# Overflow rows of an expert pair moved to the end of its step, and a weight slot handed back at the next pair's first product

## The chip, the cores and the metric

One core of one Trainium2 chip runs the kernel in one launch, all numbers in float32. The metric is the device time of a run in microseconds. The kernel is written engine by engine: PE (TensorE), ACT (ScalarE), DVE (VectorE), POOL (GpSimd) and SP (SyncE, which here issues DMAs) each have a program of their own, and only semaphores order one against another.

## The reference

One step of a small diffusion backbone over 128 context tokens and 256 latent tokens, width 1024, two layers. Layer 0 mixes tokens by grouped-query attention, layer 1 by a Hyena long convolution, whose filters are made from a small network. Each layer then applies a mixture of 32 experts: a token takes the best of 4 groups, then the best 2 of the group's 8 experts.

```
t = modulate(rmsnorm(x), shift, scale)                 # 384 tokens x 1024
combine = weights of the 2 chosen experts, 0 for the others
act = silu(t @ w_gate[e]) * (t @ w_up[e]) * combine[e] # 256 wide, per expert e
x = x + gate * sum over e of act @ w_down[e]
```

Inputs beside it are adaLN vectors, cached keys and values; outputs are both token sets after a last norm, and the context's keys and values.

## The kernel before

The experts of a layer are taken in 16 pairs (`PAIRS`). A pair's rows stand in a table of windows: 64 rows of its first expert and 64 of its second make one window of 128 rows, half of PE's columns each. A pair's first window is always worked through. A pair with an expert of more than 64 rows has further windows, the overflow rows. Their number depends on the data: `cumx` holds running counts, and every engine reads two of them (`value_load`) and runs a loop over `lo` to `hi` inside an `If` (the function `extra(q)` of each engine).

A step `q` of the first window goes so. PE multiplies the gathered, transposed rows `GT` with the pair's gate and up weights (`gate_up`, product at L849, bank 2). ACT takes the silu (L1230), DVE the product with up and the routing weight (L1655), PE transposes it (`turn_act`, L855), DVE copies it (L1658), PE multiplies with the down weights (`down`, L863, banks 4 and 5), and ACT (L1238) and DVE (L1667) copy the halves of `Y`. POOL writes the rows to memory by an indirect DMA (`scatter`, L1811). Between these, PE transposes the next pair's rows into banks 0 and 1 (`gathered(q + 1, half)`), which POOL fetched by an indirect DMA (`gather`, L1806), and ACT and DVE copy them into `GT` (L1207, L1627). In layer 0, PE, ACT, DVE and POOL also make layer 1's filters, an eighth every two steps: `taps` in odd steps, `spectra` and `sizes` in even ones, `decay(f)` on ACT after an even step's copy of `Y`. A decay needs filter inputs from memory (`load_filter`); it stands ahead of the next step's silu in ACT's program.

`extra(q)` stood at the head of step `q`, ahead of the first window's own products: PE waited for the gate and up weights, read the counts, and for an overflow window waited for the down weights and the previous pair's `Y` too, transposed `Gx`, and went through the same chain (L881, L1217, L1219, L1640, L1643, L1222, L1646). The chain of one window is serial: no other PE work stands beside it. POOL's `second(q)` fetches the pair's first overflow rows into `Gx` ahead of time, whether or not there are any.

Weights have two slots of the buffer `ring`, for even and odd pairs, with 2048 KB each of gate, up and down weights. SP issues all of it in one program order (`moe_loads`): for pair `q` it waited until pair `q - 2` had finished its gate and up products (`gu_mm`), issued gate and up, waited for that pair's down products (`dn_mm`), issued down, and behind each odd pair the filter inputs. All these DMAs go through one queue, which the 16 DMA engines serve in order. At the end of layer 0 the same slots take layer 1's projection weights (`load_win`) under the same waits.

Of the kernel before, what the change touches and what calls it, by code (L numbers as in the profile page):

```python
# [26 lines left out]
P = 128  # L27
# [4 lines left out]
TC = T // P  # L32
GRID_W = 64
DEPTH = 2
HD = 64
# [23 lines left out]
PER_LAYER = dict(  # L59
    logit_mm=1, htok_mm=6, htok_set=6, mask_set=1, place_mm=1, cum_set=1, tab_in=16, lg_set=TC, onehot=2,  # L60
    gt_mm=2 * PAIRS, gta_set=PAIRS, gtb_set=PAIRS, gu_mm=PAIRS, silu=PAIRS, act_set=PAIRS, at_mm=PAIRS, at_set=PAIRS,
# [88 lines left out]
def build(nc, a):  # L150

    ctx = ExitStack()
    with ctx:
# [253 lines left out]
        def moe_loads(sp, l):  # L407
            S_, B_ = sem, lambda name: l * PER_LAYER[name]
            sp.wait_ge(S_("htok_set"), B_("htok_set") + 2 * TC)
            sp.dma_start(hD.rearrange("(c p) d -> p c d", p=P), hTok).then_inc(S_("h_out"), 16)  # L410
            if l == 0:
                sp.wait_ge(sem("sq_mm"), SQ_BASE[2])
                load_filter(sp, 0)
            for q in range(2, PAIRS):
                sp.wait_ge(S_("gu_mm"), B_("gu_mm") + q - 1)
                load_gu(sp, l, q)
                sp.wait_ge(S_("dn_mm"), B_("dn_mm") + 2 * (q - 1))
                load_dn(sp, l, q)
                if l == 0 and q % 2 == 1:
                    load_filter(sp, q // 2)  # L420
# [26 lines left out]
        def _(sp):  # L447
# [22 lines left out]
            for b in range(2):  # L470
                for g in range(2):
                    sp.dma_start(wo[b * HD:(b + 1) * HD, 4 * g:4 * g + 4, :], wo_v[b, :, g]).then_inc(sem("wo_in"), 16)
            sp.wait_ge(sem("v_done"), TC)
            sp.dma_start(a["out_3"][0, 0].rearrange("h s d -> s h d"), V[:, 0, :].rearrange("p (h d) -> p h d", h=NKV))\
                .then_inc(sem("kv_out"), 16)
            sp.wait_ge(sem("ktok_done"), 1)
            sp.dma_start(a["out_2"][0, 0].rearrange("h s d -> s h d"), ktok.rearrange("p (h d) -> p h d", h=NKV))\
                .then_inc(sem("kv_out"), 16)
            for h in range(17, 2 * NADA):
# [11 lines left out]

            sp.wait_ge(sem("gu_mm"), PAIRS - 1)
            for n in (0, 1):
                load_win(sp, n)
            sp.wait_ge(sem("dn_mm"), 2 * (PAIRS - 1))
            load_win(sp, 2)
            load_rows(sp, 0)
            sp.wait_ge(sem("gu_mm"), PAIRS)
            for n in (3, 4):
                load_win(sp, n)  # L500
            sp.wait_ge(sem("dn_mm"), 2 * PAIRS)
            load_win(sp, 5)

# [4 lines left out]
            sp.wait_ge(sem("zf_mm"), 6)  # L508
            sp.dma_start(wout, a["hy_w_out"][0].rearrange("(k p) n -> p k n", p=P)).then_inc(sem("wout_in"), 16)
            sp.wait_ge(sem("cprod"), 6)  # L510
# [14 lines left out]
            sp.wait_ge(sem("y_out"), 16 * TC)  # L525
            sp.wait_ge(sem("kv_out"), 32)


        @block.tensor
        def _(pe):  # L530
# [246 lines left out]

            pe.wait_ge(sem("wo_in"), 64)
            pe.wait_ge(sem("oT_set"), KD)
# [9 lines left out]
            def moe(l, n_norm):  # L789
# [54 lines left out]

                def gate_up(gt, s, done):
                    gu = slot_gu(s)
                    for k in range(KD):
                        for j in range(2):
                            last = mm(bank[2][WIN * j:WIN * (j + 1), :], gt[:, k, WIN * j:WIN * (j + 1)], gu[:, :, j, k, :],  # L849
                                      start=(k == 0), stop=(k == KD - 1))  # L850
                    last.then_inc(done, 1)

# [14 lines left out]
                def extra(q):  # L867
                    s = q % 2
                    apart(pe)
                    lo = pe.value_load(cumx[0:1, q:q + 1], min_val=0, max_val=2 * PAIRS)  # L870
                    hi = pe.value_load(cumx[0:1, q + 1:q + 2], min_val=0, max_val=2 * PAIRS)
                    with pe.If(hi > lo):
                        if q >= 1:
                            pe.wait_ge(S_("y_set"), B_("y_set") + 2 * q)
                        pe.wait_ge(sem(f"dn_in_{s}"), B_("dn_in") + 16 * (q // 2 + 1))
                        pe.wait_ge(S_("xnext_in"), 16 * (l * PAIRS + q + 1))
                        apart(pe)
                        with pe.Fori(lo, hi) as x:
                            pe.wait_ge(S_("xgath"), 16 * (x + 1))
                            for k in range(KD):  # L880
                                last = tr(bank[k // 4][:, k % 4 * P:(k % 4 + 1) * P], Gx[:, k * P:(k + 1) * P], ident)  # L881
                            last.then_inc(S_("xgt_mm"), 1)
                            pe.wait_ge(S_("xgt_set"), 2 * (x + 1))
                            gate_up(GTx, s, S_("xgu_mm"))
                            pe.wait_ge(S_("xact_set"), x + 1)
                            turn_act(S_("xat_mm"))
                            pe.wait_ge(S_("xat_set"), x + 1)
                            down(s, 4, S_("xdn_mm"))
                            pe.wait_ge(S_("xy_set"), 2 * (x + 1))
# [8 lines left out]
                for q in range(PAIRS):  # L898
# [3 lines left out]
                    if q >= 1:  # L902
                        pe.wait_ge(S_("act_set"), B_("act_set") + q)
                    extra(q)
                    gate_up(GT, s, S_("gu_mm"))
                    if q + 1 < PAIRS:
# [19 lines left out]
                    if l == 0 and q % 2 == 0 and q >= 2:  # L926
                        spectra(q // 2 - 1, 2)
                        sizes(q // 2 - 1)
                if l == 0:
                    for part in range(3):  # L930
                        spectra(NF - 1, part)
                    sizes(NF - 1)
# [73 lines left out]
            for o in range(2):  # L1006
# [6 lines left out]
                for k in range(KD):  # L1013
# [13 lines left out]
                    last.then_inc(sem("inv_mm"), 1)  # L1027
            pe.wait_ge(sem("wout_in"), 16)
            pe.wait_ge(sem("gated"), 4 * KD)
# [32 lines left out]
        def _(act):  # L1062
# [107 lines left out]
            def probT_copy(j):  # L1170
                act.wait_ge(sem("probT_mm"), j + 1)
                if j == 2:
                    act.wait_ge(sem("kv_out"), 32)
# [13 lines left out]
            def moe(l, n_norm):  # L1187
# [38 lines left out]
                for q in range(PAIRS):  # L1226
                    s = q % 2
                    extra(q)
                    act.wait_ge(S_("gu_mm"), B_("gu_mm") + q + 1)
# [6 lines left out]
                    if q >= 2:  # L1236
                        act.wait_ge(S_(f"scat{s}_"), B_(f"scat{s}_") + 16 * (q // 2))
                    fn(Y[:, s, 0:HALF], bank[4][:, :], ACT.Copy).then_inc(S_("y_set"), 1)  # L1238
                    if l == 0 and q % 2 == 0:
                        decay(q // 2)  # L1240
                        if q >= 2:
                            store_spectra(q // 2 - 1)
# [39 lines left out]
        def _(dve):  # L1282
# [198 lines left out]
            def probT_copy(j):  # L1481
                dve.wait_ge(sem("probT_mm"), j + 1)
                if j == 2:
                    dve.wait_ge(sem("kv_out"), 32)
# [133 lines left out]
            def moe(l, n_norm):  # L1618
# [32 lines left out]
                for q in range(PAIRS):  # L1651
                    s = q % 2
                    extra(q)
                    dve.wait_ge(S_("silu"), B_("silu") + q + 1)
# [10 lines left out]
                    if q >= 2:  # L1665
                        dve.wait_ge(S_(f"scat{s}_"), B_(f"scat{s}_") + 16 * (q // 2))
                    v.tensor_copy(Y[:, s, HALF:D], bank[5][:, :]).then_inc(S_("y_set"), 1)  # L1667
                    if l == 0 and q % 2 == 1:
                        tap_decay(q // 2, 2)
                        tap_sums(q // 2)  # L1670
# [110 lines left out]
        def _(pool):  # L1781
# [5 lines left out]
            def moe(l):  # L1787
# [64 lines left out]
                for q in range(PAIRS):  # L1852
                    extra(q)
                    if q + 1 < PAIRS:
                        second(q + 1)
                    apart(pool)
                    if q >= 1:
# [3 lines left out]
                    if 1 <= q and q + 3 < PAIRS:  # L1861
                        pool.wait_ge(S_("gt_mm"), B_("gt_mm") + 2 * (q + 2))
                        gather(q + 3)
                scatter(PAIRS - 1)
                if l == 0:
# [79 lines left out]
```

## Time and profile before

| | us |
|---|---|
| three runs | 1273.57, 1274.27, 1279.06 (median 1274.27) |
| the profiled execution | 1280.37, its span 1278.5 |
| layer 0's expert steps, first product to last down products | 314.9 to 626.5 |
| layer 1's expert steps | 969.8 (overflow window) to 1239 |

The three runs are of the kernel without a profile; the rows below all come from the profiled execution, so sums are made against its own time. Where matmuls follow each other without a pause, a step's PE time can be read as a window of the table by stage.

### The profile page before, as it was taken

What the parts mean: (1) busy time and instruction counts of PE and PEld (TensorE: products, weight loads), DVE (VectorE), ACT (ScalarE), POOL (GpSimd) and SP (SyncE); (2) the same over time, 40 slices, a digit from 0 to 9 for tenths busy, and PEclk for the clock granted to TensorE, in tenths of its full rate; (3) what the DMA queues carried; (4) which work ended last, traced back from release to release, by engine and by line L of the source; (5) the groups of instructions that cost most, each with busy time, mean ns of one, the idle gap of its engine ahead of it and who ended that gap; (6) DMA issues with size and microseconds to landing.
All of it is one profiled execution on the core that took longest, in us unless ns stands there. A gap on an engine that the chain in (4) does not pass through costs nothing.

```text
span 1278.5 us, 14637 instructions
## 1 busy us (share of the span) xinstructions
PE 1089.1 (85%) x5429; PEld 574.4 (45%) x5429; DVE 476.8 (37%) x1014; ACT 257.0 (20%) x498; POOL 185.4 (15%) x209
## 2 busy tenths in 40 slices
PE   5799888987999789999879999989765988878864
PEld 3344555555444234443345565658662422222223
DVE  3355556234233113332263336784540111111116
ACT  2211334022333123223231110000221000000001
POOL 1020000002322023221100002130011222222100
PEclk8899989986999899999889999999967989889997
DMA  9996985532899569999870200505320899999943
GB/s 351 404 322 264 251 294 225 227 132 70 313 395 401 228 238 356 398 406 410 305 286 1 99 1 0 230 1 198 154 94 20 325 413 413 413 412 407 407 161 129
DMA packets 94241, 324.54 MB, mean 254 GB/s; under 512 B 17647, under 2 KB 33423, under 8 KB 77380
## 3 DMA queue, kind: packets, MB, share of 16 engines
q1 hardware_dynamic: 71936, 303.49, 61.3%
q0 software_dynamic: 15504, 13.37, 3.4%
q10 hardware_dynamic: 6708, 6.45, 1.4%
q8 instruction: 58, 0.95, 0.3%
q14 instruction: 35, 0.29, 0.1%
HBM read 333.22 MB, written 30.11 MB: 284 GB/s over the span
## 4 chain that ended last, share of the span: by engine, by line
PE 63%; DMA 19%; DVE 7%; issue 4%; ACT 3%; SPq 3%; POOL 0%; ACTq 0%; another core or an unknown queue 0%; POOLq 0%; DVEq 0%
PE bank L849 15%; DMA ring<-in_moe_w_up 10%; PE bank L997 10%; PE bank L863 6%; PE bank L668 3%; PE bank L1036 3%; PE bank L784 3%; DMA ring<-in_w_ada 3%; DMA hT<-in_hy_log_decay 3%; PE bank L564 3%; PE bank L599 2%; PE bank L1025 2%; PE bank L983 2%; DMA ring<-in_moe_w_down 2%; PE bank L796 2%
## 5 line engine op out<-in xcount | busy, mean ns | idle before, releaser
L849 PE MATMUL bank<-ring,work 128*64 128x512 f32 x1120 | 267.5, 633 | 44.3 <-issue 38.2
L849 PEld LDWEIGHTS bank<-ring,work 128*64 128x64 f32 x1120 | 82.5, 145 | 220.6 <-issue 216.4
L863 PE MATMUL bank<-ring,work 128*64 128x512 f32 x560 | 129.4, 604 | 4.3 <-DVE work L1643 1.5
L997 PE MATMUL bank<-hT,ring 128*128 128x384 f32 x384 | 128.0, 494 | 5.3 <-ACT hT L1134 5.3
L1655 DVE SCALAR_TENSOR_TENSOR work<-bank,work 128x256 f32<-128x256 f32 x32 | 15.5, 484 | 261.3 <-ACT work L1230 248.6
L997 PEld LDWEIGHTS bank<-hT,ring 128*128 128x128 f32 x384 | 74.0, 194 | 58.0 <-issue 9.7
L863 PEld LDWEIGHTS bank<-ring,work 128*64 128x64 f32 x560 | 37.5, 138 | 74.1 <-issue 63.4
L1230 ACT ACTIVATE work<-bank 128x256 f32<-128x256 f32 x32 | 12.3, 383 | 249.8 <-PE bank L849 249.8
L1667 DVE COPY work<-bank 128x512 f32<-128x512 f32 x32 | 22.1, 692 | 106.8 <-PE bank L863 106.8
L1806 POOL DMA_INDIRECT work<-token_vectors,work x28 | 28.7, 1026 | 199.6 <-PE bank L832 185.7
L564 PE MATMUL bank<-ring,condS 128*32 128x256 f32 x768 | 48.6, 408 | 10.0 <-DVE ada L1334 5.5
L1811 POOL DMA_INDIRECT expert_rows<-work x32 | 32.0, 1000 | 114.9 <-DVE work L1667 113.0
L599 PE MATMUL bank<-hT,const 128*128 128x256 f32 x160 | 43.8, 409 | 4.6 <-DVE hT L1365 4.6
L1036 PE MATMUL bank<-work,ring 128*128 128x128 f32 (+1 forms) x256 | 42.2, 327 | 1.7 <-DVE work L1757 1.7
L668 PE MATMUL bank<-hT,ring 128*64 128x384 f32 x256 | 43.0, 489 | 0.0
L784 PE MATMUL bank<-work,ring 128*128 128x384 f32 x128 | 41.5, 487 | 0.7 <-DVE work L1499 0.7
L1270 ACT ACTIVATE work<-bank,pc 128x128 f32<-128x128 f32 (+1 forms) x48 | 17.6, 418 | 119.8 <-PE bank L997 119.8
L1238 ACT ACTIVATE work<-bank 128x512 f32<-128x512 f32 x32 | 19.1, 598 | 111.5 <-PE bank L863 111.5
L1036 PEld LDWEIGHTS bank<-work,ring 128*128 128x128 f32 x256 | 38.4, 190 | 5.5 <-issue 2.1
L1729 DVE TENSOR_SCALAR work<-work,pc 128x385 f32<-128x385 f32 x24 | 11.5, 480 | 76.6 <-ACT work L1270 76.6
L1125 ACT ACTIVATE sq<-xT 128x384 f32<-128x384 f32 x38 | 19.7, 522 | 100.9 <-DVE xT L1421 59.2
L564 PEld LDWEIGHTS bank<-ring,condS 128*32 128x32 f32 x768 | 24.8, 116 | 33.4 <-DVE ada L1334 9.0
(269 smaller groups left out, 1481.5 us busy)
## 6 DMA issues: line engine op xcount, KB each, us to landing
ring<-in_moe_w_gate SPq DMA_DIRECT2D x32, 2048.0 KB
ring<-in_moe_w_up SPq DMA_DIRECT2D x32, 2048.0 KB
ring<-in_moe_w_down SPq DMA_DIRECT2D x32, 2048.0 KB
ring<-in_w_ada SPq DMA_DIRECT2D x24, 2048.0 KB, 12.5
ring<-in_hy_w_in SPq DMA_DIRECT2D x6, 2048.0 KB, 20.4
filter_spectra<-work ACTq DMA_DIRECT2D x8, 768.0 KB
work<-expert_rows SPq DMA_DIRECT2D x16, 384.0 KB, 6.7
ring<-filter_spectra SPq DMA_DIRECT2D x2, 3072.0 KB, 12.1
```

The lines of the kernel that those rows point to most:

```text
L564: last = mm(ada_bank(t)[32 * j:32 * j + 32, 0:256], condS[:, 4 * hk + k, :], w[:, k, 256 * j:256 * j + 256], start=(hk == 0 and k == 0), s ...
L599: last = mm(dst, m[:, off:off + P], smdf[:, part if part < 2 else r, c, :], start=(j == 0), stop=(j == len(ops) - 1))
L668: last = mm(bank[m % 2][b * HD:(b + 1) * HD, 0:T], wq[:, k, h * HD:(h + 1) * HD], hT[:, k, :], start=(k == 0), stop=(k == KD - 1))
L784: last = mm(bank[m % 2][:, 0:T], wo[:, k, m * P:(m + 1) * P], oT[:, k, :], start=(k == 0), stop=(k == KD - 1))
L796: last = mm(bank[c][:, 0:NG + NE], hT[:, k, c * P:(c + 1) * P], rout[:, l, k, :], start=(k == 0), stop=(k == KD - 1))
L849: last = mm(bank[2][WIN * j:WIN * (j + 1), :], gt[:, k, WIN * j:WIN * (j + 1)], gu[:, :, j, k, :], start=(k == 0), stop=(k == KD - 1))
L863: last = mm(bank[b + hf][WIN * j:WIN * (j + 1), :], AT[:, k, WIN * j:WIN * (j + 1)], dn[:, j, k, hf * HALF:(hf + 1) * HALF], start=(k == 0 ...
L983: last = mm(b[:, :], m[:, off:off + P], ztok[o][:, c, hf * HALF:(hf + 1) * HALF], start=(j == 0), stop=(j == len(ops) - 1))
L997: last = mm(bank[n % 2][:, 0:T], w[:, k, (n % 4) * P:(n % 4 + 1) * P], hT[:, k, :], start=(k == 0), stop=(k == KD - 1))
L1036: last = mm(bank[4 + m % 2][:, lo:hi], wout[:, k, m * P:(m + 1) * P], st[:, 2, k, a0:a1], start=(k == 0), stop=(k == KD - 1))
L1806: ind(out=G[:, q % 2, :], out_offset=None, in_=hD, in_offset=at_rows(tab[:, 4 * q + 1:4 * q + 2]), bounds_check=T - 1, oob_is_err=False).t ...
L1811: ind(out=yD, out_offset=at_rows(tab[:, 4 * q:4 * q + 1]), in_=Y[:, q % 2, :], in_offset=None, bounds_check=2 * T - 1, oob_is_err=False).t ...
```

## The change

Four things, besides semaphores that are merged to make room for a new one (`wo_in` and `wout_in` into `proj_in`, `kv_out` into `y_out`, with the counts of their waits adapted).

1. PE, ACT and DVE call `extra(q)` at the end of step `q`, after the copy of `Y`. PE there waits for the next pair's `GT` copies, since banks 0 and 1 hold them, and for this pair's `Y` ahead of the window's down products; the wait for the down weights is gone.
2. A new semaphore `slot_free` rises at the first product of each pair's gate and up products from pair 1 on, and once more, on a product of one element, at the end of the layer.
3. SP waits for that alone and then issues gate, up and down of pair `q` together.
4. POOL takes `scatter(q - 1)` and `gather(q + 3)` first in its turn, then `extra(q)` and `second(q + 1)`.

```
# SP
-                sp.wait_ge(S_("gu_mm"), B_("gu_mm") + q - 1)
+                sp.wait_ge(S_("slot_free"), B_("slot_free") + q - 1)
                 load_gu(sp, l, q)
-                sp.wait_ge(S_("dn_mm"), B_("dn_mm") + 2 * (q - 1))
                 load_dn(sp, l, q)
...
-            sp.wait_ge(sem("gu_mm"), PAIRS - 1)
-            for n in (0, 1):
+            sp.wait_ge(sem("slot_free"), PAIRS - 1)
+            for n in range(3):
                 load_win(sp, n)
-            sp.wait_ge(sem("dn_mm"), 2 * (PAIRS - 1))
-            load_win(sp, 2)
             load_rows(sp, 0)
-            sp.wait_ge(sem("gu_mm"), PAIRS)
-            for n in (3, 4):
+            sp.wait_ge(sem("slot_free"), PAIRS)
+            for n in range(3, 6):
                 load_win(sp, n)
-            sp.wait_ge(sem("dn_mm"), 2 * PAIRS)
-            load_win(sp, 5)
# PE, gate_up
+                            if begun is not None and k == 0 and j == 0:
+                                last.then_inc(begun, 1)
# PE, extra
                     with pe.If(hi > lo):
-                        if q >= 1:
-                            pe.wait_ge(S_("y_set"), B_("y_set") + 2 * q)
-                        pe.wait_ge(sem(f"dn_in_{s}"), B_("dn_in") + 16 * (q // 2 + 1))
+                        if q + 1 < PAIRS:
+                            copied(q + 1)
...
                             turn_act(S_("xat_mm"))
+                            pe.wait_ge(S_("y_set"), B_("y_set") + 2 * (q + 1))
# PE, steps
-                    extra(q)
-                    gate_up(GT, s, S_("gu_mm"))
+                    gate_up(GT, s, S_("gu_mm"), S_("slot_free") if q >= 1 else None)
...
                         sizes(q // 2 - 1)
+                    extra(q)
+                mm(bank[3][0:1, 0:1], ones[:, 0:1], ones[:, 0:1], start=True, stop=True).then_inc(S_("slot_free"), 1)
# ACT, steps
-                    extra(q)
                     act.wait_ge(S_("gu_mm"), B_("gu_mm") + q + 1)
...
                     fn(Y[:, s, 0:HALF], bank[4][:, :], ACT.Copy).then_inc(S_("y_set"), 1)
+                    extra(q)
# DVE, steps
-                    extra(q)
                     dve.wait_ge(S_("silu"), B_("silu") + q + 1)
...
                     v.tensor_copy(Y[:, s, HALF:D], bank[5][:, :]).then_inc(S_("y_set"), 1)
+                    extra(q)
# POOL, steps
-                    extra(q)
-                    if q + 1 < PAIRS:
-                        second(q + 1)
-                    apart(pool)
                     if q >= 1:
                         scatter(q - 1)
...
                         gather(q + 3)
+                    apart(pool)
+                    extra(q)
+                    if q + 1 < PAIRS:
+                        second(q + 1)
+                    apart(pool)
```

## Rows read from the trace of the kernel before

**Rows 1.** The page: span, the costliest group, one DMA issue line.

```profile
span 1278.5 us, 14637 instructions
...
L849 PE MATMUL bank<-ring,work 128*64 128x512 f32 x1120 | 267.5, 633 | 44.3 <-issue 38.2
...
ring<-in_moe_w_gate SPq DMA_DIRECT2D x32, 2048.0 KB
```

**Rows 2.** Windows: length, then busy time by engine; clock, DMA share, GB/s last.

```profile
core 0: us, PE busy (x) PEld busy (x) DVE busy (x) ACT busy (x) POOL busy (x), PEclk, DMA share, GB/s
325.90:420.08 94.18, 89.36 (x430) 39.61 (x429) 31.24 (x45) 30.78 (x43) 22.85 (x26) 1.00 1.02 394
...
481.60:615.39 133.79, 130.44 (x603) 55.84 (x603) 44.07 (x63) 37.22 (x53) 36.00 (x38) 1.00 1.02 395
996.20:1208.38 212.18, 178.11 (x812) 64.75 (x810) 31.61 (x55) 21.74 (x41) 43.26 (x54) 0.93 1.02 408
...
1047.17:1226.48 179.31, 147.81 (x639) 50.70 (x639) 25.21 (x44) 17.38 (x33) 31.62 (x40) 0.91 1.00 406
```

**Rows 3.** Windows: single steps and overflow windows of layer 0.

```profile
314.90:333.99 19.09, 19.07 (x98) 9.67 (x100) 1.60 (x3) 2.46 (x4) 6.46 (x8) 0.85 0.52 183
333.99:348.71 14.72, 14.64 (x66) 5.30 (x62) 4.18 (x7) 6.04 (x10) 4.44 (x6) 1.00 0.98 378
...
420.41:438.54 18.13, 14.74 (x58) 5.38 (x59) 2.29 (x4) 1.58 (x3) 0.00 (x0) 0.83 0.69 277
...
457.06:473.42 16.36, 12.25 (x60) 4.32 (x60) 2.29 (x4) 3.48 (x6) 0.00 (x0) 1.00 0.60 232
...
488.26:506.85 18.59, 18.59 (x93) 8.95 (x94) 6.44 (x10) 7.24 (x10) 8.66 (x9) 1.00 1.02 380
```

**Rows 4.** Chain of waits: start, length, what ran or was waited for.

```profile
398.21 21.87 DMA ring<-in_moe_w_down
...
596.98 18.41 DMA hT<-in_hy_log_decay
...
621.34 5.15 PE bank L863 x16
...
659.79 90.71 PE bank L997 x272
...
1208.38 1.87 issue
...
1224.65 1.83 issue
```

**Rows 5.** Timeline of PE: start, length; idle time before, and who ended it.

```profile
420.41 1.97 PE L881 MATMUL bank<-const,work 128*128 128x128 f32 x8 [4.91 <-DMA ring<-in_moe_w_down]
...
459.64 7.09 PE L849 MATMUL bank<-ring,work 128*64 128x512 f32 x32 [1.51 <-ACT work L1217]
...
969.78 1.96 PE L881 MATMUL bank<-const,work 128*128 128x128 f32 x8 [17.77 <-DMA work<-token_vectors,curx]
```

**Rows 6.** Timeline of DVE: the copies of pair 0's rows in both layers.

```profile
311.94 0.69 DVE L1627 COPY work<-bank 128x512 f32<-128x512 f32 x1 [3.42 <-remote]
...
952.81 0.69 DVE L1627 COPY work<-bank 128x512 f32<-128x512 f32 x1 [2.03 <-PE bank L825]
```

**Rows 7.** Timeline of SP: issues of gate weights.

```profile
324.85 0.38 SPq L399 DMA_DIRECT2D ring<-in_moe_w_gate  x1
...
480.54 0.37 SPq L399 DMA_DIRECT2D ring<-in_moe_w_gate  x1
...
995.11 0.37 SPq L399 DMA_DIRECT2D ring<-in_moe_w_gate  x1
```

**Rows 8.** Timeline of POOL in layer 1, at the table's landing.

```profile
962.97 1.07 POOL L1806 DMA_INDIRECT work<-token_vectors,work  x1 [3.23 <-DMA work<-slot_table]
```

**Rows 9.** DMA issues: count, size of one, median us to landing.

```profile
out_dram<-work SPq DMA_DIRECT2D x3, 512.0 KB, 2.6
```

More of the change, by code:

```diff
@@ L59 @@
 PER_LAYER = dict(
-    logit_mm=1, htok_mm=6, htok_set=6, mask_set=1, place_mm=1, cum_set=1, tab_in=16, lg_set=TC, onehot=2,
+    slot_free=PAIRS, logit_mm=1, htok_mm=6, htok_set=6, mask_set=1, place_mm=1, cum_set=1, tab_in=16, lg_set=TC, onehot=2,
     gt_mm=2 * PAIRS, gta_set=PAIRS, gtb_set=PAIRS, gu_mm=PAIRS, silu=PAIRS, act_set=PAIRS, at_mm=PAIRS, at_set=PAIRS,
@@ L471, in _ @@
                 for g in range(2):
-                    sp.dma_start(wo[b * HD:(b + 1) * HD, 4 * g:4 * g + 4, :], wo_v[b, :, g]).then_inc(sem("wo_in"), 16)
+                    sp.dma_start(wo[b * HD:(b + 1) * HD, 4 * g:4 * g + 4, :], wo_v[b, :, g]).then_inc(sem("proj_in"), 16)
             sp.wait_ge(sem("v_done"), TC)
             sp.dma_start(a["out_3"][0, 0].rearrange("h s d -> s h d"), V[:, 0, :].rearrange("p (h d) -> p h d", h=NKV))\
-                .then_inc(sem("kv_out"), 16)
+                .then_inc(sem("y_out"), 16)
             sp.wait_ge(sem("ktok_done"), 1)
             sp.dma_start(a["out_2"][0, 0].rearrange("h s d -> s h d"), ktok.rearrange("p (h d) -> p h d", h=NKV))\
-                .then_inc(sem("kv_out"), 16)
+                .then_inc(sem("y_out"), 16)
             for h in range(17, 2 * NADA):
@@ L508, in _ @@
             sp.wait_ge(sem("zf_mm"), 6)
-            sp.dma_start(wout, a["hy_w_out"][0].rearrange("(k p) n -> p k n", p=P)).then_inc(sem("wout_in"), 16)
+            sp.dma_start(wout, a["hy_w_out"][0].rearrange("(k p) n -> p k n", p=P)).then_inc(sem("proj_in"), 16)
             sp.wait_ge(sem("cprod"), 6)
@@ L524, in _ @@
                 sp.dma_start(y_out[c], yout[:, c, :]).then_inc(sem("y_out"), 16)
-            sp.wait_ge(sem("y_out"), 16 * TC)
-            sp.wait_ge(sem("kv_out"), 32)
+            sp.wait_ge(sem("y_out"), 16 * TC + 32)
         @block.tensor
@@ L776, in _ @@
                     prob_tr(2 * c - 1)
-            pe.wait_ge(sem("wo_in"), 64)
+            pe.wait_ge(sem("proj_in"), 64)
             pe.wait_ge(sem("oT_set"), KD)
@@ L843, in gathered, with gate_up @@
                         gather_turn(q, half)
-                def gate_up(gt, s, done):
+                def gate_up(gt, s, done, begun=None):
                     gu = slot_gu(s)
@@ L1027, in _ @@
                     last.then_inc(sem("inv_mm"), 1)
-            pe.wait_ge(sem("wout_in"), 16)
+            pe.wait_ge(sem("proj_in"), 80)
             pe.wait_ge(sem("gated"), 4 * KD)
@@ L1172, in probT_copy @@
                 if j == 2:
-                    act.wait_ge(sem("kv_out"), 32)
+                    act.wait_ge(sem("y_out"), 32)
                     act.wait_ge(sem("tab_clear"), 16 * DEPTH)
@@ L1483, in probT_copy @@
                 if j == 2:
-                    dve.wait_ge(sem("kv_out"), 32)
+                    dve.wait_ge(sem("y_out"), 32)
                     dve.wait_ge(sem("tab_clear"), 16 * DEPTH)
```

## The prediction

> **What bounds the kernel now.** The page first: one core, 1278.5 us, and one group of products far ahead of all others, the experts' gate and up products of L849 [rows 1]. So to the two expert layers, by windows. There the DMA is the full resource: in layer 0 at a share of 1.02 from 325.90 to 420.08 and from 481.60 to 615.39, in layer 1 at 1.02 from 996.20 to 1208.38 and at 1.00 on to 1226.48 [rows 2]. A pair's weights are three loads of 2048 KB [rows 1], 6.3 MB. Layer 1 shows their pace: the eleven pairs from 1047.17 to 1226.48 take 16.3 us each, while PE is busy for 147.81 of 179.31 us, 13.4 a pair [rows 2]. Layer 0's steps are 14.72 and 18.59 us by turns, filter work included [rows 3], 33.3 for two; its DMA also carries filter inputs, spectra and gathers, and is as full. So in a full stretch every landing moves with the moment at which its first load is issued, whatever PE wins meanwhile. The chain of waits says so at the ends: layer 0 leaves over the landing of the last filter inputs, 596.98 + 18.41 = 615.39, and layer 1's last steps start from the ends of weight loads, 1208.38 and 1224.65 [rows 4].
>
> Overflow windows: three are taken, ahead of pairs 6 and 7 of layer 0 (from 420.41 and 457.06) and of pair 0 of layer 1 (from 969.78) [rows 3, 5]. While PE works one through, both slots are full and soon nothing loads: that is where layer 0's two full stretches break.
>
> **The change part by part.** I follow the start of each full stretch.
>
> (a) *The counts.* PE read two counts and branched between the wait for the weights and the first product: 1.87 and 1.83 us in the chain [rows 4]. They now stand behind a step's last products and run while these drain. Pair 0 of layer 0 can start after the copy that ends at 311.94 + 0.69 = 312.6 [rows 6], 0.2 for the wait: 312.8 instead of 314.9 [rows 3], **2.1 earlier**.
>
> (b) *The slot handed back later, layer 0.* Load 2 was issued after pair 0's gate and up products, at 324.85 [rows 7]. Now it goes at the first product of pair 1: 333.99 [rows 3] - 2.1 + 0.6 for a product (633 ns mean [rows 1]) + 0.1 = 332.6. That is 7.7 late, and as the stretch is full its landings move by 7.7. Down weights of pair 6 landed at 398.21 + 21.87 = 420.08 [rows 4], the up weights ahead of them by at least one load, 2.1 MB at 394 GB/s = 5.3 us, so near 414; plus 7.7, and 0.3 for the wait: pair 6 starts at about 422. PE's idle 4.91 us before 420.41, for those down weights [rows 5], go, since the window now follows its pair's down products.
> From there PE's own work: step 18.6, window, step 14.7, window. A window costs 15.6: the second one's 16.36 [rows 3], less 0.8 of the 1.51 us that PE waited for ACT's copy in it [rows 5]; a copy alone takes 0.69, and the rest was ACT's decay, which now comes after the window. The first one's 18.13 was at a granted clock of 0.83, after idling [rows 3]; PE comes busy now. 422 + 64.5 = 486.5 for pair 8, which started at 488.26 [rows 3].
> Load 9 was issued after pair 7's gate and up products, at 480.54 [rows 7]; now at 486.5 + 0.7 = 487.2, **6.7 later**. From there to 615.39 the DMA is full, so the last filter inputs land 6.7 later, and with them ACT's last decay and the down products at 621.34 [rows 4] that wait behind it. Pair 8 starts 1.7 earlier, and that lead is not kept.
> Bounds: if no load holds PE up before pair 6, it starts at 420.41 - 4.91 - 2.1 = 413.4, 8.6 sooner, and the term is -1.9; if both windows cost 18.13, it is +11.8. I take 6.7, since the windows up to 420.08 are full.
>
> (c) *Layer 1.* Pair 0 waited, with its window first, until 969.78 for the window's gather, PE idle for 17.77 us [rows 5]. Its own rows were copied by 952.81 + 0.69 = 953.5 [rows 6]: it now starts at 953.7. Its DVE product needs the slot table, which POOL has at 962.97 [rows 8], before the ten microseconds of first products end. With layer 0's first step of 19.1 [rows 3] it is done at 972.8, when the gather is in. Window 15.6: pair 1 at 988.4, load 2 issued at 989.1 instead of 995.11 [rows 7], **6.0 earlier**. The DMA is full from there, so the last up weights land 6.0 earlier, and the 1.83 of counts between landing and product go: **-7.8**. Bounds: the first step had a granted clock of 0.85 [rows 3]; at full clock it is 2.9 shorter, -10.7. If the last step meets a slow clock, as the first window did (18.13 against 15.6), -5.3. Neither is likelier: -7.8.
>
> (d) *Hand-over.* A load now waits for its neighbour's landing. From landing to its first byte: 0.1, a product 0.6 (twice that at the 1.2 GHz level), 0.1, issue 0.4 [rows 7], and at most the whole 2.6 that 512 KB take from issue to landing [rows 9]: 3.8 to 4.4. Beneath it run the neighbour's down weights, 2.1 MB at 408 GB/s [rows 2] = 5.1. Covered, by about 1 us: 0. If it isn't, each pair pays the difference; below 0 it can't go, as a full DMA carries nothing sooner.
> The rows don't tell the 16 DMA engines apart. The Trainium skill ("DMA: Bandwidth & Descriptors", "Why a DMA increments its semaphore by 16 and not by 1") says that these finish a transfer independently and the semaphore counts the last of them. No row here shows it; by it, early engines idle at each hand-over, which a deep queue hid, and the sum would turn to that of the first rival.
>
> (e) *The rest.* On ACT and DVE the counts move behind the copy of Y, beside PE's next gate and up products (7.09 [rows 5]); only at the end of layer 0 does DVE's tap product follow at once. Between 0 and PE's 1.83; I take 0.3, for they can be read during the copy's 0.69. POOL: scatter and gather now stand ahead of the window's steps, earlier than before; the next window's gather is queued behind them and needed a step later. What waits inside a window (PE for the next pair's copies and for Y, POOL for the window's rows) has been done while the step's last products ran. Behind SP's new wait stand the filter inputs, in the same order, and at the end of layer 0 the projection weights: due with the products at 659.79 [rows 4], they are now issued at pair 15's first product. Behind filter inputs that land at 622, three loads, 6.3 MB at 395 GB/s [rows 2], are in by 638. Nothing. Merged semaphores and one tiny product per layer: nothing.
>
> Sum: + 6.7 + 0.3 - 7.8 = -0.8. The profiled execution took 1280.37 us for a span of 1278.5; this makes 1279.6. The median of the runs shown, 1274.27, lies 6.1 below, and the same -0.8 gives **1273.5 us**. A difference within 0.5% (6.4 us) is no change here.
>
> **The rivals.**
> *Gaps (slower).* At each hand-over the DMA runs dry because the first byte comes later than the last down byte. For: the cover exceeds the delay by only 1 us. Against: load 2 of layer 0, issued onto an empty queue at 324.85, fills the window that begins 1 us later [rows 2, 7]. It decides from a delay of 5.1 on. There are 13 hand-overs in layer 1 and 10 in layer 0's full stretches: at 5.6 it costs 23 x 0.5 = 11.5, 1285; at 6, 21, 1294.
> *PE's lead is kept (faster).* Layer 0's tail has slack, and the last filter inputs land with PE's lead of 1.7. For: two steps of PE take 33.3, two pairs in layer 1 only 32.6. Against: a share of 1.02 over all of 481.60 to 615.39 [rows 2]. Then -1.7 + 0.3 - 7.8 = -9.2: 1265.
> *It doesn't do what it says.* Layer 1's load 2 is held by something else, and only + 7.0 is left, 1281. Nothing in the code holds it.
>
> **How the numbers follow.** Forecast 0.55, its own range with the bounds of (b) and (c) 1267 to 1280; 0.44 of it is no change, 0.055 to either side. Gaps 0.18, slower. Lead kept 0.25, of which 0.225 is faster and 0.025 no change. Nothing done 0.02, of it half no change. No change is then 0.48, and I round to faster 0.28, no change 0.48, slower 0.24. The range holds the lead kept and the milder half of the gaps: 1263 to 1285.
>
> **What would show it.** (a) The first expert product of layer 0 near 312.8, and 0.3 us from a landing to the product. (b) Pair 6 near 422 with no wait for down weights, windows of 15.6 behind pairs 6 and 7, pair 8 near 486.5, the last filter inputs landing near 622. (c) Layer 1's pair 0 started by its copy, and load 2 about 6 us earlier against the layer's start. (d) DMA share still 1.00 to 1.02 and 16.3 us a pair over pairs 4 to 14. It is wrong if that pitch is over 17 (gaps), or if the filter inputs land before 616 (lead kept).

## The result, and the profile after

The changed kernel takes 1282.11 us (median of 20 runs, 1277.4 to 1288.32) against 1273.06 for the kernel before on the same chip: a ratio of 1.007, 95% interval 1.0059 to 1.0082. It is about 9 us slower; the forecast was no change.

The page of the changed kernel, its span and its costliest group, which answer to [rows 1]:

```profile
span 1282.3 us, 14712 instructions
...
L843 PE MATMUL bank<-ring,work 128*64 128x512 f32 x1120 | 268.9, 636 | 46.1 <-DMA ring<-in_moe_w_up 37.3
```

The products themselves are as before (636 ns against 633), and their idle time, which the reads of the counts ended before ("issue" on the page), is now ended by the landing of weights. The page says no more than that; the time is lost in places that only the layers' windows show. Executions differ by some us before the experts begin (in eight executions of kernels that are alike up to there, layer 0's first expert product lies between 306.4 and 312.1), so what follows is measured inside the layers. Here pair 0's copy on DVE [rows 6] ends at 307.49 + 0.69 = 308.18:

```profile
307.49 0.69 DVE L1624 COPY work<-bank 128x512 f32<-128x512 f32 x1 [1.65 <-PE bank L819]
```

The first product starts at 308.30. The windows of the changed kernel, with the columns of [rows 2]: pair 0's and pair 1's steps; window 6 from its gate and up products on; window 7 whole; pair 8's step; layer 0 from load 9 to the last filter inputs; pairs 4 to 14 of layer 1.

```profile
308.30:324.60 16.30, 16.28 (x98) 9.49 (x100) 1.60 (x3) 2.86 (x4) 7.53 (x10) 1.00 0.12 31
324.60:339.30 14.70, 14.62 (x66) 5.30 (x62) 4.17 (x7) 6.92 (x10) 4.27 (x5) 1.00 0.87 335
433.13:447.21 14.08, 11.18 (x51) 3.71 (x51) 2.09 (x4) 1.55 (x3) 0.00 (x0) 1.00 0.07 21
...
470.69:490.00 19.31, 15.64 (x58) 5.80 (x59) 2.77 (x5) 1.58 (x3) 0.00 (x0) 0.80 0.00 1
...
490.00:516.90 26.90, 19.54 (x90) 10.20 (x91) 5.86 (x10) 7.59 (x11) 8.75 (x10) 0.92 0.72 271
491.08:630.56 139.48, 127.85 (x569) 55.30 (x566) 39.45 (x57) 35.34 (x51) 35.63 (x40) 0.95 0.95 369
1050.00:1228.90 178.90, 148.15 (x638) 50.65 (x638) 24.49 (x43) 17.36 (x33) 32.45 (x41) 0.91 1.01 405
```

Two of these answer to [rows 3] and don't fit it: window 7 takes 19.31 us at a granted clock of 0.80, a mean of the two levels (before 16.36 at 1.00, the upper one), and pair 8's step takes 26.90 (before 18.59). PE's timeline names what PE waited for ahead of each; the first line is window 6, which waits for nothing:

```profile
431.27 1.07 PE L876 MATMUL bank<-const,work 128*128 128x128 f32 x8
...
470.69 1.97 PE L876 MATMUL bank<-const,work 128*128 128x128 f32 x8 [8.64 <-DMA work<-token_vectors,curx]
...
514.83 1.87 PE L607 MATMUL bank<-const,hT 128*128 128x1 f32 x8 [7.15 <-POOL hT L1872]
```

So PE stood for 8.64 us before window 7, until its rows were gathered, and for 7.15 us at the end of pair 8's step, until POOL had summed a filter's sizes. Both come from POOL's program, whose timeline after window 6 is this (a line's bracket holds the idle time and what ended it):

```profile
447.61 1.00 POOL L1818 DMA_INDIRECT expert_rows<-work,curx  x1 [22.98 <-DVE work L1643]
455.26 0.19 POOL L1823 COPY curx<-work 128x4 int32 x1 [6.66 <-DMA expert_rows<-work,curx]
456.33 1.03 POOL L1826 DMA_INDIRECT work<-token_vectors,curx  x1 [0.88 <-POOL curx L1823]
464.41 0.19 POOL L1834 COPY curx<-work 128x4 int32<-128x4 int32 x1 [7.06 <-DMA work<-token_vectors,curx]
465.37 1.01 POOL L1836 DMA_INDIRECT work<-token_vectors,curx  x1 [0.77 <-POOL curx L1834]
...
512.16 1.81 POOL L1870 TENSOR_TENSOR hT<-work 128x768 f32<-128x768 f32 x1
514.06 0.71 POOL L1872 TENSOR_TENSOR hT<-hT 128x256 f32<-128x256 f32 x1
```

and the same three transfers in the kernel before:

```profile
439.15 1.01 POOL L1821 DMA_INDIRECT expert_rows<-work,curx  x1 [26.63 <-DVE work L1646]
442.40 0.18 POOL L1826 COPY curx<-work 128x4 int32 x1 [2.25 <-DMA expert_rows<-work,curx]
443.46 1.04 POOL L1829 DMA_INDIRECT work<-token_vectors,curx  x1 [0.87 <-POOL curx L1826]
445.89 0.19 POOL L1837 COPY curx<-work 128x4 int32<-128x4 int32 x1 [1.40 <-DMA work<-token_vectors,curx]
446.85 1.03 POOL L1839 DMA_INDIRECT work<-token_vectors,curx  x1 [0.77 <-POOL curx L1837]
...
449.22 1.81 POOL L1872 TENSOR_TENSOR hT<-work 128x768 f32<-128x768 f32 x1
```

These are the scatter of the window's rows, the gather of the pair's further rows and the gather of the next pair's overflow rows, each waiting for the one ahead; behind them, at 449.22, come the sums of a filter's sizes, here without holding PE up. Before, scatter to last gather's issue took 446.85 - 439.15 = 7.7 us; after, 465.37 - 447.61 = 17.8. The SP timelines show what differs. Issues of gate weights, first before (load 8), then after (loads 2, 8 and 9 of layer 0, load 2 of layer 1):

```profile
445.66 0.38 SPq L399 DMA_DIRECT2D ring<-in_moe_w_gate  x1
```

```profile
325.65 0.38 SPq L399 DMA_DIRECT2D ring<-in_moe_w_gate  x1
...
448.28 0.38 SPq L399 DMA_DIRECT2D ring<-in_moe_w_gate  x1
...
491.08 0.37 SPq L399 DMA_DIRECT2D ring<-in_moe_w_gate  x1
...
1000.78 0.37 SPq L399 DMA_DIRECT2D ring<-in_moe_w_gate  x1
```

Before, load 8 was issued when the first two transfers were practically through; after, it goes 0.7 us behind the scatter, and the chain runs beside a full weight load. The DMA view of 456.3 to 464.2, the further rows' gather (packets, MB, busy share; then KB left out, us from issue to landing):

```profile
q1 hardware_dynamic: 465, 2.76, 83.9%
q10 hardware_dynamic: 468, 0.48, 17.0%
q0 software_dynamic: 144, 0.00, 1.0%
...
work<-token_vectors,curx POOLq DMA_INDIRECT x1, 7.8
```

This pair has no further rows, so the gather moves nothing, and its 144 packets still take 7.8 us beside the weights (q1) and a spectra store (q10). The store isn't needed for that: behind window 7 the scatter takes 10.05 us to the next piece of work, and in the DMA view of that time (490.4 to 500.4) the only other queue with more than one packet is SP's, with load 9.

```profile
490.41 1.59 POOL L1818 DMA_INDIRECT expert_rows<-work,curx  x1 [21.39 <-DVE work L1643]
500.46 0.18 POOL L1823 COPY curx<-work 128x4 int32 x1 [8.46 <-DMA expert_rows<-work,curx]
```

The end of the layer follows, in the chain of waits (answering to [rows 4]): the last filter inputs land at 630.56, the projections start at 673.56, and in layer 1 the 1.83 of counts has become 0.03.

```profile
613.36 17.20 DMA hT<-in_hy_log_decay
...
673.56 26.51 PE bank L994 x77
...
1228.91 0.03 issue
```

Layer 0, from 0.2 us behind pair 0's copy to the first projection product: 659.79 - 312.8 = 347.0 before [rows 4, 6], 673.56 - 308.3 = 365.3 after, +18.3 (forecast: +7.0). From there to the end of the span: 618.7 before, 608.7 after, -10.0 (forecast: -7.8). Sum +8.3; the medians of the runs differ by 9.05. (The two profiled spans differ by only 3.8, because in this execution the experts begin 4.5 us earlier.)

### The profile page after: what moved, and what is told of

The parts are those of the page before. It is cut to its first block, busy times and chain, and to the rows that moved or that the text cites. A ratio compares the mean times of both kernels' runs of the same rounds, so it can differ in the third digit from the quotient of the medians.

```text
span 1282.3 us, 14712 instructions
## 1 busy us (share of the span) xinstructions
PE 1093.1 (85%) x5433; PEld 577.4 (45%) x5433; DVE 479.4 (37%) x1014; ACT 253.3 (20%) x496; POOL 185.1 (14%) x209
## 4 chain that ended last, share of the span: by engine, by line
PE 57%; DMA 27%; DVE 6%; SPq 3%; ACT 3%; issue 2%; POOL 0%; ACTq 0%; DVEq 0%; POOLq 0%
DMA ring<-in_moe_w_up 16%; PE bank L994 10%; PE bank L843 10%; PE bank L859 5%; DMA hT<-in_hy_log_decay 4%; PE bank L662 3%; PE bank L1033 3%; PE bank L778 3%; DMA ring<-in_w_ada 3%; PE bank L558 3%; PE bank L1022 2%; PE bank L819 2%; PE bank L980 2%; PE bank L790 2%; PE bank L593 2%
## 5 line engine op out<-in xcount | busy, mean ns | idle before, releaser
L843 PEld LDWEIGHTS bank<-ring,work 128*64 128x64 f32 x1120 | 84.5, 146 | 221.5 <-issue 165.3
L859 PEld LDWEIGHTS bank<-ring,work 128*64 128x64 f32 x560 | 38.6, 140 | 75.5 <-issue 67.1
L1234 ACT ACTIVATE work<-bank 128x512 f32<-128x512 f32 x32 | 19.1, 597 | 114.5 <-PE bank L859 108.9
L1267 ACT ACTIVATE work<-bank,pc 128x128 f32<-128x128 f32 (+1 forms) x48 | 17.6, 418 | 118.5 <-PE bank L994 118.5
## 6 DMA issues: line engine op xcount, KB each, us to landing
filter_spectra<-work ACTq DMA_DIRECT2D x8, 768.0 KB, 16.7
```

Of the source, the lines that this page charges most:

```text
L859: last = mm(bank[b + hf][WIN * j:WIN * (j + 1), :], AT[:, k, WIN * j:WIN * (j + 1)], dn[:, j, k, hf * HALF:(hf + 1) * HALF], start=(k == 0 ...
```

## The experiments

Theory T: POOL's chain behind a window, three transfers one behind the other, now stands ahead of the sums and of the next window's rows and runs beside a full weight load; it costs what layer 0 lost. Rival R: the slot's later hand-over costs it, through later loads. All ratios are to the kernel before, with 95% intervals. The last two columns are the layer lengths as above (of e3 and e8 from the first product, which has reads ahead of it).

| kernel | ratio | layer 0 | from there |
|---|---|---|---|
| before | 1 | 347.0 | 618.7 |
| changed | 1.007 (1.0059 to 1.0082) | 365.3 | 608.7 |
| changed, again | 1.0068 (1.0044 to 1.0093) | 362.4 | 608.3 |
| e1 sums first | 1.0031 (1.0013 to 1.0049) | 357.8 | 609.6 |
| e2 no further rows | 0.998 (0.9958 to 1.0002) | 354.8 | 609.4 |
| e4 slot free at end | 1.0027 (1.0009 to 1.0044) | 362.8 | 608.0 |
| e5 load 8 held | 0.9967 (0.9951 to 0.9982) | 352.5 | 608.4 |
| e3 later slot alone | 1.0375 (1.0349 to 1.0402) | 370.9 | 638.8 |
| e6 sums first, load held | 0.9946 (0.9925 to 0.9967) | 348.1 | 609.3 |
| e7 the same, slot free at end | 0.9922 (0.9897 to 0.9946) | 348.2 | 606.0 |
| e8 one read | 1.0125 (1.0096 to 1.0154) | 367.1 | 616.5 |
| e8 two reads | 1.0201 (1.0163 to 1.0238) | 364.7 | 621.8 |

**The control.** The changed kernel unaltered, beside the later ones.

> The changed kernel itself, unaltered, run beside the others so that they are compared on one chip. Any theory: ratio to the kernel before 1.006 to 1.008.

1.0068, as expected. PE's two waits are there again (6.91 and 6.44 us). Its profiled execution has a layer 0 3 us shorter than the first one's, so single profiles are read to about that.

**e1, sums first.**

```
# POOL, steps
                         scatter(q - 1)
-                    if l == 0 and q % 2 == 0 and q >= 2:
-                        size_sums(q // 2 - 1)
...
                         gather(q + 3)
+                    if l == 0 and q % 2 == 1 and q + 1 < PAIRS:
+                        size_sums(q // 2)
                     apart(pool)
                     extra(q)
```

> The changed kernel with one move on POOL: in layer 0 the sums over a filter's sizes stand ahead of the overflow window's steps of the same pair, not behind them and the next scatter. Theory T (POOL's chain behind a window, slowed by the weight loads, now stands ahead of what PE needs): PE's wait of 7.15 us for these sums in pair 8's step goes, the step is back from 26.9 to about 18.6 us, and all behind it comes about 8 us earlier: 1274 against 1282 for the changed kernel, ratio to the kernel before 1.000 to 1.002. The late window of pair 7 (PE idle for 8.64 us) stays. Rival R (the loads are issued later, the DMA's lost time in layer 0 costs the time whatever POOL does): no change, ratio 1.006 to 1.008.

The sums now start at 487.00, and pair 8's step is one of PE's work without a hole:

```profile
485.27:503.90 18.63, 18.63 (x92) 9.41 (x92) 6.75 (x9) 4.95 (x6) 4.94 (x5) 1.00 0.90 350
```

Layer 0 is 7.5 us shorter than the changed kernel's (4.6 than in its second execution); the runs show 4 to 5 of the 8 (1.0031, a little over the forecast's 1.002). R expected no change and falls for this part.

**e2, no further rows.** It leaves out second windows of a pair; this input has none.

```
# POOL, in the loop of a window
-                            apart(pool)
-                            ind(out=Gx, out_offset=None, in_=hD, in_offset=at_rows(curx[:, 1:2]),
-                                bounds_check=T - 1, oob_is_err=False).then_inc(S_("xgath"), 16)
-                            pool.wait_ge(S_("xgath"), 16 * (x + 2))
# PE, in the loop of a window
-                            pe.wait_ge(S_("xgath"), 16 * (x + 1))
```

> The changed kernel without the gather of a further window's rows behind each window (it leaves out second windows of a pair, of which this input has none). POOL's chain behind a window is then two transfers and not three. Theory T: the gather of 7.8 us behind pair 6's window goes, with its wait of about 9 us, so pair 7's window has its rows at about 461 and starts behind its pair's down products (-8.6 us), and behind pair 7's window the sums over the sizes are 9.6 us earlier, so PE's wait of 7.15 us for them goes too (-8). Together 15 to 17 us: about 1266, ratio to the kernel before 0.993 to 0.996. Rival R (late loads): no change, 1.006 to 1.008.

0.998: 11 us faster than the changed kernel, with no load or slot touched. The size was over-estimated by 4 to 6. Up to pair 9's first product the lead is 15.0 us (193.6 behind pair 0's, against 208.6), as T has it; at the end of the layer 10.5 are left, so what was missed lies behind pair 8. PE's line and the window of window 7:

```profile
465.39 1.38 PE L875 MATMUL bank<-const,work 128*128 128x128 f32 x8 [2.32 <-DMA work<-token_vectors,curx]
...
465.39:484.22 18.83, 15.16 (x58) 5.30 (x59) 2.77 (x5) 1.58 (x3) 0.00 (x0) 0.82 0.27 108
```

The window's rows were still late, by 2.32 us, and the window still took 18.83 us at a granted clock of 0.82: of the 3.4 us that window 7 lost at the lower clock, the shorter wait gave back only 0.5.

**e4, slot free at the end of the step.**

```
# PE
-                    gate_up(GT, s, S_("gu_mm"), S_("slot_free") if q >= 1 else None)
+                    gate_up(GT, s, S_("gu_mm"))
...
                     extra(q)
-                mm(bank[3][0:1, 0:1], ones[:, 0:1], ones[:, 0:1], start=True, stop=True).then_inc(S_("slot_free"), 1)
+                    mm(bank[3][0:1, 0:1], ones[:, 0:1], ones[:, 0:1], start=True, stop=True).then_inc(S_("slot_free"), 1)
```

> The changed kernel with the slot given back by a tiny product at the end of a pair's step, behind its window, instead of at the next pair's first product. Theory T: the hand-over costs little, since the DMA was full over pairs 1 to 6, 9 to 15 and layer 1; only behind the windows, where the DMA is empty, loads 8 and 9 come 1.4 us earlier: 1279 to 1282, ratio to the kernel before 1.004 to 1.007, both POOL waits still there. Rival R (the hand-over costs the time): most of the 9 us comes back, 1274, ratio 0.999 to 1.002.

1.0027, between the two: PE's two waits are still there (7.59 and 6.46 us), as T says, but about 5 us are won where T gave 0 to 3. In layer 1 the first products of pairs 0 to 3 span 62.9 us instead of 65.0: load 2, behind that layer's one window, goes at the window's end. By pair 15 only 1.1 of this is left, and where the rest of the 5 us lies is within what single profiles tell. So R holds for a part of a few us and not for the 9.

**e5, load 8 held.** POOL's order is the changed kernel's; only SP waits.

```
# SP, layer 0
                 sp.wait_ge(S_("slot_free"), B_("slot_free") + q - 1)
+                if l == 0 and q == 8:
+                    sp.wait_ge(S_("xnext_in"), 16 * (l * PAIRS + q))
                 load_gu(sp, l, q)
```

> The changed kernel with the loads of pair 8 in layer 0 held on SP until the rows of pair 7's window have landed, so that POOL's chain behind pair 6's window meets an empty DMA. Theory T: its three transfers take 2.4 to 3.2 us each instead of 7.3, 7.8 and 4.8, the rows are there at about 458 and pair 7's window starts behind its pair's down products instead of 8.6 us late; load 8 goes some 9 us later than now, at about 457.5, and still lands before pair 8 needs it. The wait in pair 8's step stays. 1273 to 1275, ratio to the kernel before 1.000 to 1.002. Rival R (late loads cost the time): load 8 is later still, so slower by up to 9 us: 1282 to 1291, ratio 1.007 to 1.014.

This tells the theories apart by sign: a load issued 8.8 us later (460.85 against a first product at 312.1, in the changed kernel 448.28 against 308.3) makes the kernel faster, 0.9967. POOL's timeline, SP's issue of load 8 and the window of window 7's products:

```profile
449.60 1.00 POOL L1820 DMA_INDIRECT expert_rows<-work,curx  x1 [22.98 <-DVE work L1645]
453.08 0.19 POOL L1825 COPY curx<-work 128x4 int32 x1 [2.48 <-DMA expert_rows<-work,curx]
454.15 1.03 POOL L1828 DMA_INDIRECT work<-token_vectors,curx  x1 [0.88 <-POOL curx L1825]
456.57 0.19 POOL L1836 COPY curx<-work 128x4 int32<-128x4 int32 x1 [1.40 <-DMA work<-token_vectors,curx]
457.53 1.01 POOL L1838 DMA_INDIRECT work<-token_vectors,curx  x1 [0.77 <-POOL curx L1836]
...
460.85 0.38 SPq L399 DMA_DIRECT2D ring<-in_moe_w_gate  x1
...
465.70:479.77 14.07, 11.18 (x50) 3.70 (x51) 2.08 (x4) 0.98 (x2) 0.00 (x0) 1.00 0.90 373
```

The chain is back to 7.9 us from scatter to last issue, window 7 starts without a wait and at full clock. The gain is 13 us and not the 8.6 of the idle time that T had counted (1.000 to 1.002): the window itself is 3.4 shorter (15.9 from its transposes, like window 6, against 19.31), now that PE comes to it straight from its own work. PE's wait for the sums stays, 6.53 us.

**e3, the later slot alone.** The windows stand ahead of their pair's products again on all four engines (the diff of the change without its `extra` and POOL parts).

> The change with the windows put back ahead of their pair's products on every engine, so that of the change only the later hand-over of the slot is left. It prices that half alone. By the rule that in a full stretch every landing moves with the issue of its first load, and that a hand-over itself costs nothing: load 2 of layer 0 goes at pair 1's first product, 334.6 and not 324.85, so pair 6 is 9.8 late; load 8 now goes behind pair 7's window, at about 484, and lands just in time; load 9 goes at pair 8's first product, about 498.6 and not 480.54, so layer 0 ends about 18 late; in layer 1 load 2 goes at 1004.9 and not 995.11, 9.8 late. Together 28: about 1302, ratio to the kernel before 1.020 to 1.024. Rival (each hand-over leaves a gap in the DMA of 0.5 us and more): a pitch of layer 1's pairs above 16.8 us and a ratio of 1.030 or more. Rival (the full DMA has slack, late loads cost little): below 1.012.

1.0375: 48 us slower, far over my 28. By the profile 20 of it lie in layer 1 and 26 in layer 0 (370.9 from the first product, 659.79 - 314.92 = 344.9 before). In layer 1 load 2 moves as expected (9.4 later against the first projection product, forecast 9.8); what I missed there is the pitch. Pairs 4 to 14:

```profile
1077.90:1266.40 188.50, 152.09 (x640) 51.60 (x640) 25.20 (x44) 17.35 (x33) 32.05 (x40) 0.90 0.98 384
```

17.1 us a pair instead of 16.3, over the 16.8 that I had set for gaps: 9 us over these pairs. Here the counts stand between the landing and the product that hands the slot back, so the next load's bytes should come 1.8 us later than in the changed kernel, beyond the cover of the neighbour's down weights; e8 tests this. In layer 0 I missed something else: load 9 goes 28 us later, against the first product, where 18 was forecast. Load 7 now goes 0.5 us behind the scatter of window 6, POOL's chain takes 17.6 us from there to its last issue, and PE waits in pair 6's step for the sums behind it. SP's issue of load 7, and PE:

```profile
442.42 0.37 SPq L399 DMA_DIRECT2D ring<-in_moe_w_gate  x1
...
464.56 1.87 PE L607 MATMUL bank<-const,hT 128*128 128x1 f32 x8 [5.56 <-POOL hT L1871]
```

That is T's collision in the order of the kernel before, where the same sums behind the same chain held nothing up. So the later slot alone brings a load beside POOL's chain.

**e8, reads of counts put back at that place.**

```
# PE, ahead of gate_up in each step
+                    apart(pe)
+                    pe.value_load(cumx[0:1, q + 0:q + 1], min_val=0, max_val=2 * PAIRS)
```

> The changed kernel with one register read of a count (its value unused) put back on PE between the landing of a pair's weights and the pair's first product, which gives the slot back. It tells the edge of the hand-over's cover: 5.1 us of the neighbour's down weights against 3.8 to 4.4 us from landing to the next load's bytes. One read is about half of the 1.83 us of counts, 0.9. Theory G (the cover is real and has an edge): 4.7 to 5.3, so a gap of 0 to 0.2 a pair, pitch of layer 1's pairs 4 to 15 still 16.3 to 16.5, with 4 us for steps without full DMA 0 to 8 us slower than the changed kernel, ratio to the kernel before 1.007 to 1.013. Rival (no such edge, PE's slack takes it up): 1.007 to 1.010 and 16.3.

> As the one before with two reads, 1.83 us. Theory G: 5.6 to 6.2 us against a cover of 5.1, a gap of 0.5 to 1.1 in each of 23 hand-overs: pitch 16.8 to 17.4 us in layer 1, 12 to 25 us slower and some 5 more for steps without full DMA; ratio to the kernel before 1.018 to 1.030. This would also account for the kernel with the later slot alone, whose pairs took 17.1 and which had these reads at the same place. Rival (no such edge, PE has 3 us of slack a pair and takes the reads up): pitch 16.3, ratio 1.007 to 1.012.

Pairs 4 to 14 of layer 1, with one read, then with two:

```profile
1052.40:1238.00 185.60, 148.24 (x638) 51.45 (x638) 25.22 (x44) 17.38 (x33) 33.57 (x42) 0.91 0.99 392
```

```profile
1056.00:1240.60 184.60, 146.33 (x638) 50.97 (x638) 25.21 (x44) 17.35 (x33) 33.77 (x43) 0.91 1.00 396
```

7 us slower than the changed kernel with one read and 17 with two (1.0125 and 1.0201), the first at the upper end of what was expected, the second inside. The pitches are 16.87 and 16.78, so these two profiles don't tell one read from two in this stretch. Over the same pairs it is 16.26 to 16.45 in six executions without a read there (the changed kernel twice, e1, e2, e5 and e6). Against these both show the edge, and it lies nearer than I had it: with one read of about 0.9 us 16.3 to 16.5 was expected. The rival without an edge falls by the two pitches and by the ratio with two reads; the ratio with one read alone would not exclude it.

**e6 and e7, both cures, and the slot free at the end of the step.** Where the pair ahead has an overflow window, SP holds a pair's load until the rows of that window have landed; it reads the counts for this. The sums stand as in e1; e7 has e4's edit beside.

```
# SP
...
+                lo = sp.value_load(cumx[0:1, q - 1:q], min_val=0, max_val=2 * PAIRS)
+                hi = sp.value_load(cumx[0:1, q:q + 1], min_val=0, max_val=2 * PAIRS)
                 sp.wait_ge(S_("slot_free"), B_("slot_free") + q - 1)
+                with sp.If(hi > lo):
+                    sp.wait_ge(S_("xnext_in"), 16 * (l * PAIRS + q))
                 load_gu(sp, l, q)
```

> The changed kernel with both cures: the sums over the sizes ahead of the window's steps on POOL, and a pair's load held until the next window's rows have landed wherever the pair ahead of it has a window (SP reads the counts; that holds the loads of pairs 7 and 8 in layer 0, and pair 7's rows are due early). Theory T: both waits of PE are gone, layer 0 ends some 4 us earlier than with the hold alone (0.9967) and 13 to 17 us earlier than in the changed kernel: 1266 to 1269, ratio to the kernel before 0.991 to 0.995. If the layer's end is set by the loads and not by these waits, the two cures don't add: 0.996 to 0.998.

> As the one before, and the slot given back by a tiny product at the end of the step instead of at the next pair's first product. Alone this gave 4 to 5 us (1.0027 against 1.007). Theory T: it is worth 1 to 5 us here too, since load 9 goes 1.4 us earlier behind the window and every load in a full stretch follows: ratio to the kernel before 0.988 to 0.993. Rival (what it gave was in the POOL waits): no difference to the one before.

e6 is at 0.9946 and e7 at 0.9922, 1264.65 us: both beat the kernel before and the changed one, e7 by about 10 and 19 us, and both lie inside what T expected. Their intervals overlap, so that e7 beats e6 isn't shown beyond doubt. In e6 pair 8's step and layer 1's pairs 4 to 14 are

```profile
481.30:499.90 18.60, 18.59 (x90) 9.40 (x90) 6.75 (x9) 4.94 (x6) 4.96 (x5) 1.00 0.89 348
1036.50:1216.40 179.90, 144.72 (x638) 49.91 (x638) 25.21 (x44) 17.38 (x33) 33.48 (x42) 0.93 1.01 404
```

## Why the prediction was wrong

**(e) failed, and with it the verdict.** It said of POOL: "the next window's gather is queued behind them and needed a step later", and charged nothing. What the step of 14.7 us had to hold was never added up: a scatter, a gather of further rows and the next window's gather, in series, from the end of one window to the head of the next. At the durations of the kernel before they fit. But they were durations beside an empty DMA, and the same change issues load 8 at that very moment. Beside the load they took 7.7, 8.1 and 5.3 us from issue to the next piece of work, and window 7 came 8.64 us late and at a granted clock of 0.80 (holding load 8 alone, e5, gives back 13 us). "Scatter and gather now stand ahead of the window's steps, earlier than before" looked at one side of the exchange: what stands ahead of the chain is early, but the next turn's sums for the filter now stand behind it, and PE needs them at the end of pair 8's step (e1: 4 to 5 us by the runs, 7.5 by the profile). The order is not the whole of it: in e3 the sums stand where they stood before, and PE waits for them too (5.56 us), once load 7 goes beside the chain. With both mended (e6) layer 0 is at 348.1, 14 to 17 us below the changed kernel's two executions.

The Trainium skill ("DMA: Bandwidth & Descriptors", "Queues, rings and completion order") says that each DMA engine takes turns between the queues that have work, a packet at a time. The rows agree that queues share: POOL's 144 packets got through while 933 of the other two queues did. Whether turns alone make the 7.8 us they don't show, since nothing here tells whether the packets that the view counts are the ones that take turns.

**(a) right.** 0.1 us from the copy to the first product, and in layer 1 0.03 where 1.83 stood.

**(b) right in direction, too high, then overtaken.** Pair 6 came 104.5 us behind the first product, with no wait for its down weights at window 6; the forecast had 422 - 312.8 = 109.2. Of the 4.7, 2.5 are load 2, issued 17.3 behind the first product and not 19.8, since pair 0's step ran at full clock (16.30 us) and I had kept 19.09 at 0.85 [rows 3]; the rest is the early landing of the up weights, for which I only had a bound. They landed at 410.6 (16.7 us from their issue), and PE came to them 2.2 later: not these weights set pair 6's start, as I had it, but PE's own pair 5, held for 2.59 us by the decay behind filter inputs that landed at 399.60. Window 6 took 15.9 from its transposes (forecast 15.6). From window 7 on the step is (e)'s: load 9 went 182.8 behind the first product instead of 174.4, and the hole in pair 8's step (DMA share 0.72) took 4.6 more from the stretch to the last filter inputs (139.5 us; without the hole e1 has 133.0 and e6 134.3, and the kernel before 134.9). With (e)'s failure mended the term comes out near +1, not +6.7: e6 has 348.1 against 347.0.

**(c) right, a little small.** Load 2 of layer 1 lies 327.2 behind the first projection product, before 335.3 [rows 4, 7]: 8.1 earlier, where 6.0 was forecast, since pair 0's step took 16.4 us and not 19.1; with the counts that makes the -10.0, inside the bounds of -10.7 to -5.3. One reading was wrong: 1224.65 is not the end of a weight load but of PE's own down products (1220.99 + 3.65), so the counts stood twice in the last stretch of the chain and not once.

**(d) right, by a smaller margin than claimed.** Pitch 178.90 / 11 = 16.26 us against 16.30 [rows 2], share 1.01. The rule of the Trainium skill that is cited there, that DMA engines finish a transfer apart from each other, would have turned the sum to the rival's gaps; this pitch shows none. But the cover exceeds the delay by less than the 0.9 us of one read, and not by 1 us: with one read the pitch is 16.87 (e8). By how much it exceeds it stays open, for two reads cost the pitch no more than one.

**The sum.** e6, in which (e)'s failure is mended, is 7 us faster than the kernel before (0.9946), where the sum had -0.8. So the other terms together were some 6 us too high, most of it in (b), and this hid part of what (e) cost: that the time came out only about 10 us off is in part luck. The bounds of (b) and (c) put together give 1262 to 1281; how they were narrowed to 1267 to 1280 the prediction doesn't say.

**The rivals.** Gaps didn't come, though e3 and e8 show that they would have if the counts had stayed where they were: moving them is what made the later hand-over bearable. PE's lead was not kept either; the tail moved with load 9. The slower outcome came by a mechanism that I hadn't named. Neither of my two signs of error (a pitch over 17, filter inputs before 616) appeared, since both looked at the DMA queue of the weights and not at POOL's.

## What to carry to other kernels

When a step is moved on every engine, write down for each engine what then stands behind its longest serial chain, and add that chain up against the time until the next user: here three indirect transfers against one step of 14.7 us. Price a transfer by a row in which the other queues are as busy as they will be after the change; holding back a bulk load that isn't urgent can be worth more than issuing it early. And before trusting a cover of 1 us, put a known delay of half that size into it.

## What the runs showed of the hardware that was not expected

- An indirect gather that moves no data takes 2.4 us from issue to the next copy with no weights loading and 8.1 beside a weight load; the scatter of a window's rows 3.0 to 3.5 us with none, 7.7 beside load 8 and 10.05 beside load 9.
- After 8.64 us of idling PE's clock was granted at 0.80 over the whole of window 7, 3.4 us for one window, and after only 2.32 us (e2) at 0.82, 2.9 us; the windows that follow PE's own work (window 6; window 7 in e5) took 15.9 us at 1.00.
- One register read on PE ahead of the product that frees a slot, repeated in every step, cost 7 us over the kernel, and two cost 17.
